# A two-layer diffusion backbone step: first modulation in fourths of the channels instead of halves

**Profile.** One profiled execution on the slowest core, in us unless ns is written; L12 is line 12 of the kernel. 1 busy time (PEld: TensorE's weight loads), 2 busy tenths in 40 slices (PEclk: granted clock), 3 DMA queues, 4 the chain that ended last, 5 costly groups with the idle time before them and its releaser, 6 DMA issues.

```text
span 1406.3 us, 17000 instructions
## 1 busy us (share of the span) xinstructions
PE 1349.5 (96%) x6717; PEld 1125.1 (80%) x6717; DVE 1134.7 (81%) x1031; ACT 811.2 (58%) x812; POOL 243.1 (17%) x338
## 2 busy tenths in 40 slices
PE   4999989999999999989999999999999999999995
PEld 3787557799999986788888888888888888888884
DVE  2697866567687656658999999999999999999997
ACT  4432764423232223355777777777777777777772
POOL 4000580000000013001999200000000000000101
PEclk9999999999999999989999999999999999999998
DMA  9967344854554437537899999999999999999991
GB/s 313 382 224 268 131 147 160 307 200 159 180 179 155 175 135 246 207 135 288 278 409 385 369 412 372 375 395 351 415 375 372 412 357 391 392 354 410 369 414 57
DMA packets 119239, 409.75 MB, mean 291 GB/s; under 512 B 8386, under 2 KB 31091, under 8 KB 102259
## 3 DMA queue, kind: packets, MB, share of 16 engines
q1 hardware_dynamic: 111376, 382.24, 71.8%
q0 software_dynamic: 6704, 23.14, 5.4%
q10 hardware_dynamic: 1074, 3.23, 0.6%
HBM read 398.58 MB, written 9.99 MB: 291 GB/s over the span
## 4 chain that ended last, share of the span: by engine, by line
PE 89%; POOL 4%; DVE 3%; DMA 1%; ACT 1%; issue 1%; SPq 0%; POOLq 0%; DVEq 0%; ACTq 0%
PE ps L1814 27%; PE ps L1816 27%; PE ps L1815 27%; PE ps L2195 1%; POOL xn L724 1%; DMA raw<-in_ada_w 1%; POOL o_rstd L722 1%; PE ps L1884 1%; PE ps L2096 1%; DVE ring_lo L1611 1%; POOL o_msq L720 1%; PE ps L2038 1%; PE ps L1860 1%; DMA gbc<-in_cache_v 1%; PE ps L1825 1%
## 5 line engine op out<-in xcount | busy, mean ns | idle before, releaser
L1611 DVE TENSOR_TENSOR ring_lo<-raw,ring_hi 128x2048 fp32r<-128x2048 f32 (+1 forms) x210 | 450.5, 2167 | 35.1 <-ACT ring_hi L1047 34.8
L1047 ACT ACTIVATE ring_hi<-raw 128x2048 fp32r<-128x2048 f32 (+1 forms) x210 | 381.3, 1820 | 122.4 <-PE ps L1816 116.8
L1814 PE MATMUL ps<-ring_hi,xe 128*128 128x512 f32 x536 | 212.1, 396 | 2.0 <-DVE xe L1671 1.1
L1816 PE MATMUL ps<-ring_lo,xe 128*128 128x512 f32 x536 | 209.7, 391 | 0.0
L1815 PE MATMUL ps<-ring_hi,xe 128*128 128x512 f32 x536 | 209.6, 391 | 0.0
L823 ACT ACTIVATE ring_hi<-raw 128x2048 fp32r<-128x2048 f32 x52 | 99.2, 1913 | 165.5 <-PE ps L1816 155.9
L1191 DVE TENSOR_TENSOR ring_lo<-raw,ring_hi 128x2048 fp32r<-128x2048 f32 x52 | 118.2, 2288 | 80.9 <-ACT ring_hi L823 80.7
L1611 DVE TENSOR_TENSOR ring_lo_more<-raw,ring_hi_more 128x2048 fp32r<-128x2048 f32 (+1 forms) x70 | 151.6, 2166 | 12.6 <-ACT ring_hi_more L1047 12.6
L1047 ACT ACTIVATE ring_hi_more<-raw 128x2048 fp32r<-128x2048 f32 (+1 forms) x70 | 127.4, 1820 | 39.1 <-PE ps L1816 37.8
L1814 PEld LDWEIGHTS ps<-ring_hi,xe 128*128 128x128 f32 x536 | 101.2, 189 | 22.5 <-DVE xe L1671 1.6
L1816 PEld LDWEIGHTS ps<-ring_lo,xe 128*128 128x128 f32 x536 | 101.1, 189 | 21.2
(11 more groups left out here) (325 smaller groups left out, 2447.9 us busy)
## 6 DMA issues: line engine op xcount, KB each, us to landing
raw<-in_w_gu_e SPq DMA_DIRECT2D x128, 1024.0 KB, 8.9
raw<-in_w_down_e SPq DMA_DIRECT2D x88, 1024.0 KB, 9.3
raw<-in_w_gu_e SPq DMA_DIRECT2D x64, 768.0 KB, 7.2
raw<-in_ada_w SPq DMA_DIRECT2D x40, 1024.0 KB, 5.7
raw<-in_w_gu SPq DMA_DIRECT2D x44, 512.0 KB, 4.8
raw<-in_w_qkv SPq DMA_DIRECT2D x12, 1024.0 KB, 9.9
raw<-in_w_down SPq DMA_DIRECT2D x11, 1024.0 KB, 5.1
raw<-in_ada_w SPq DMA_DIRECT2D x16, 512.0 KB, 13.3
```

The lines of the kernel that those rows point to most:

```text
L1047: act.activation(ehi[m % RINGM][:, 0:w], raw[:, (MOE_U0 + m) % RAW, 0:w], ACT.Copy).then_inc(hi_ready, 1)
L1611: dve.tensor_tensor(elo[m % RINGM][:, 0:w], raw[:, (MOE_U0 + m) % RAW, 0:w], ehi[m % RINGM][:, 0:w].bitcast(F32), ALU.subtract).then_inc(l ...
L1814: pe.matmul(out, l_hi, r_hi, start=first, stop=False)
L1816: return pe.matmul(out, l_hi, r_lo, start=False, stop=last)
```

**Timings so far.**

- time, median of 3 runs: 1411.51 us (1411.1 to 1412.07)
- the profiled execution: 1408.14 us, span 1406.3 us
- TensorE (PE) busy: 1349.5 us, 96%
- VectorE (DVE) busy: 1134.7 us, 81%
- ScalarE (ACT) busy: 811.2 us, 58%
- HBM read: 398.58 MB; 291 GB/s over the span with the writes
- granted TensorE clock, mean: 0.985

**Computes.**

```python
m = jax.nn.silu(cond) @ w + b                 # w: (1024, 6 * 1024), one per layer
s1, sc1, g1, s2, sc2, g2 = split(m, 6)        # for the prompt's condition and the sample's
h = rmsnorm(x, norm1_g_0) * (1.0 + sc1) + s1
q, k, v = split(h @ w_qkv, 3)                 # w_qkv: (1024, 3072); q, k of the sample are rotated
o = diff_attend(q, k, v, lam0)                # 8 heads, two softmaxes a head, cached keys and values
x = x + g1 * (rmsnorm(o, subln_g) * 0.8) @ w_o
x = x + g2 * swiglu(rmsnorm(x, norm2_g_0) * (1.0 + sc2) + s2)
...                                           # layer 1: Fourier mixing, then top-2-of-8 experts
```

**Change tried.** The stream begins with two modulation units for 256 channels of shift and scale ("quart": four 128-row blocks, two vectors, 256 columns) and a projection unit that fits them ("qk": two 128-row blocks by 1024 columns, queries only). Three more such groups follow; from the second on, the order of requests is first modulation half of the fourth, projection unit, second modulation half. x is requested tile by tile among them. The modulation of a fourth is read by TensorE between the tiles of the projection of the fourth before (`project_quarter`), and turned behind its second tile. The vectors for lambda are loaded and used later. Of the second modulation six units are folded by VectorE and the last two are multiplied by TensorE; both, and the reduction of the folded sums, come one projection unit earlier. The turn of the first head and its scores move into the last projection unit, into other PSUM banks and into buffers of their own in `fold0`. What is computed stays the same. The core of the diff:

```diff
@@ -57,14 +57,16 @@
 NU = len(FFN_UNITS)
-QKV_UNITS = [("qkv", n, kh) for kh in range(2) for n in range(2)] + [("qkv", n, kh) for n in range(2, 6) for kh in range(2)]
+QKV_UNITS = [("qk", q, 0) for q in range(4)] + [("qkv", n, kh) for n in range(2, 6) for kh in range(2)]
 ITEMS = HEADS * TILES
 FOLDED = (1, 4)
 BY_PE = tuple(g for g in range(1, 6) if g not in FOLDED)
-FOLD_QKV = {1: (0,), 2: (1,), 3: (2,), 5: (3,), 7: (4, 5), 9: (6, 7)}
-ROPE_AT = {3: 0, 4: 1, 6: 2, 8: 3}
-FIRST = 8
+FOLD_QKV = {2: (0,), 3: (1,), 7: (2, 3), 9: (4, 5)}
+FOLD_TO = {1: 6, 4: KC}
+FOLD_BASE = {1: 0, 4: 6}
+ROPE_AT = {4: 0, 5: 1, 6: 2, 8: 3}
+FIRST = 8 + KC - FOLD_TO[1]
 LATE = ITEMS - TILES
@@ -84,12 +86,18 @@
 def stream_before_experts():
-    s = [("half", 0, 0), ("half", 0, 1), ("half", 0, 2), ("half", 0, 3), QKV_UNITS[0],
-         ("half", 1, 0), ("half", 1, 1), QKV_UNITS[1], ("half", 1, 2), ("half", 1, 3)]
+    s = []
     for i, u in enumerate(QKV_UNITS):
-        if i >= 2:
+        if u[0] == "qk":
+            s.append(("quart", u[1], 0))
+            if u[1]:
+                s += [u, ("quart", u[1], 1)]
+            else:
+                s += [("quart", u[1], 1), u]
+        else:
             s.append(u)
         s += [("ada", 1, k) for k in FOLD_QKV.get(i - 2, ())]
+    s += [("ada", 1, k) for k in range(FOLD_TO[1], KC)]
     wo = [("wo", n, kh) for n in range(2) for kh in range(2)]
     s.append(wo[0])
     for i in range(ITEMS):
@@ -125,6 +133,8 @@
 LAST = N_EXP - 1
 TURN_K = 2
 TURN_X_K = 5
+MODS = 4
+TURNS = 1
 TURN_LAST_N = 2
 LAST_UNITS = 3
@@ -363,6 +373,7 @@
         obuf = xn
         yacc = xn
         waves = xn[:].rearrange("p t n -> p (t n)").rearrange("p (u t g k) -> p u t g k", u=2, t=TILES, g=4)
+        first_q_head, first_k_head = fold0[:, 0:TOK], fold0[:, TOK:TOK + HALF]
         folds = {1: (fold0[:], gbc[:].rearrange("p c n -> p (c n)")),
                  4: (fold0[:], h32[:].rearrange("p k n -> p (k n)")[:, 0:UNIT])}
         final_g = mrow[:, 0:2, :].rearrange("p a n -> p (a n)")
@@ -524,13 +542,15 @@
             for r, src in enumerate((t["c_ctx"], t["c"].rearrange("b n -> (b n)"))):
                 sp.dma_start(cvecs[8 * r:8 * r + 8, :], src.rearrange("(k p) -> k p", p=P)).then_inc(cvecs_loaded, 16)
+            x_rows = [t["x_prompt"].rearrange("b p n -> (b p) n")] + [
+                t["x_sample"].rearrange("b (t p) n -> t (b p) n", p=P)[k] for k in range(2)]
+            sp.dma_start(x[:, 0, :], x_rows[0]).then_inc(x_loaded[0], 16)
             for u, (kind, a, b) in enumerate(STREAM):
                 if u >= RAW:
                     slot_free(sp, u - RAW)
                 load(u % RAW, kind, a, b, (t["w_gu_0"], t["w_down_0"]))
-                if u == 0:
-                    sp.dma_start(x[:, 0, :], t["x_prompt"].rearrange("b p n -> (b p) n")).then_inc(x_loaded, 16)
-                    sp.dma_start(x[:, 1:3, :], t["x_sample"].rearrange("b (t p) n -> (b p) t n", p=P)).then_inc(x_loaded, 16)
+                if u in (1, 2):
+                    sp.dma_start(x[:, u, :], x_rows[u]).then_inc(x_loaded[u], 16)
             for m in range(NM):
                 slot = (MOE_U0 + m) % RAW
                 if m < RAW:
@@ -619,8 +638,6 @@
             pool.memset(mhalf[:], -0.5).then_inc(const_ready, 1)
             pool.memset(ones[:], 1.0).then_inc(const_ready, 1)
             load_first_bias()
-            for r, name in enumerate(("lambda_q1_0", "lambda_k1_0", "lambda_q2_0", "lambda_k2_0")):
-                pool.dma_start(lamv[:, r, :], t[name].partition_broadcast(P)).then_inc(lam_loaded, 16)
             for c in range(2):
                 for r in range(2):
@@ -685,12 +702,14 @@
             pool.wait_ge(const_ready, 2)
             norm_pool(0)
             load_bias(1)
+            for r, name in enumerate(("lambda_q1_0", "lambda_k1_0", "lambda_q2_0", "lambda_k2_0")):
+                pool.dma_start(lamv[:, r, :], t[name].partition_broadcast(P)).then_inc(lam_loaded, 16)
             for c, name in enumerate(("rope_cos", "rope_sin")):
                 pool.dma_start((cos, sin)[c][:], t[name].rearrange("(t p) n -> p t n", p=P)).then_inc(rope_loaded, 16)
             pool.dma_start(iota[:], t["iota"]).then_inc(route_loaded, 16)
             pool.dma_start(tri[:], t["tri"]).then_inc(route_loaded, 16)
             pool.dma_start(wr[:], t["w_router_1"].rearrange("(k p) n -> p k n", p=P)).then_inc(route_loaded, 16)
-            pool.wait_ge(modv_ready, 2)
+            pool.wait_ge(modv_ready, MODS)
             load_bias(2)
             pool.wait_ge(qkv_sb, 3 * 3 + 1)
             pool.dma_start(t["k_ctx"], kbuf[:, 0, :]).then_inc(ctx_stored, 16)
@@ -889,48 +914,73 @@
                 act.activation(ring_hi[:, QKV0, cols], raw[:, u % RAW, cols],
                                ACT.Copy).then_inc(hi_ready, 1)
+            def first_high(q, k):
+                act.wait_ge(h32_ready, 3 * q + k + 1)
+                act.wait_ge(h32_upper, 3 * q + k + 1)
+                part = (slice(None), slice(2 * q, 2 * q + 2), slice(k * P, (k + 1) * P))
+                act.activation(h_hi[part], h32[part], ACT.Copy).then_inc(hhi_ready, 1)
+            def first_modulate(q, k):
+                act.wait_ge(mod_a_ready, q + 1)
+                act.wait_ge(xb_sb, k + 1)
+                kc, cols = 2 * q + 1, slice(k * P, (k + 1) * P)
+                act.activation(h32[:, kc, cols], h32[:, kc, cols], ACT.Identity,
+                               scale=mod_a[:, 0, kc, COND[k]:COND[k] + 1],
+                               bias=modv[:, 0, 0, kc, COND[k]:COND[k] + 1]).then_inc(h32_upper, 1)
+                first_high(q, k)
+            def lambda_exp():
+                act.wait_ge(lam_sum, 2)
+                act.activation(lams[:, 2:4], lams[:, 0:2], ACT.Exp).then_inc(cond_tanh_lam_exp, 1)
+            first_square(0)
+            first_scaled(0)
+            keep_turned(0)
+            first_square(1)
+            first_scaled(1)
             first_split_hi(0)
...
+            first_modulate(0, 0)
+            first_split_hi(1)
+            first_square(2)
+            for k in (1, 2):
+                keep_turned(k)
+                first_modulate(0, k)
+            for q in range(1, MODS):
+                split_hi(QKV0 + q)
                 for k in range(TILES):
...
+                    first_modulate(q, k)
+                if q == 2:
+                    lambda_exp()
+            def keep_projected(n, k):
+                if n < 2:
+                    act.wait_ge(qkv_acc, 2 * k + n + 1) if k < 2 else act.wait_ge(unit_used, MODS)
+                elif k < 2:
+                    act.wait_ge(qkv_acc, 2 * n + k + 1)
+                else:
+                    act.wait_ge(unit_used, 2 * n + 2)
+                act.activation((qbuf, kbuf, v)[n // 2][:, k, (n % 2) * HALF:(n % 2 + 1) * HALF],
+                               ps[:, (n % 2) * 3 + k, :], ACT.Copy).then_inc(qkv_sb, 1)
+            def head_turned():
+                act.wait_ge(qkT_ps, 1)
+                act.activation(first_k_head, ps[:, 6, :], ACT.Copy).then_inc(kT_sb, 1)
+            for s in range(2, len(QKV_UNITS) + 1):
+                if s == MODS:
+                    for k in range(TILES):
+                        keep_projected(0, k)
+                if s + 2 < len(QKV_UNITS) + 1:
                     split_hi(QKV0 + s + 2)
...
+                if s == MODS:
                     for k in range(TILES):
...
+                        keep_projected(1, k)
+                if s > MODS and QKV_UNITS[s - 1][2] == 1:
+                    for k in range(TILES):
+                        keep_projected(QKV_UNITS[s - 1][1], k)
+                        if (s, k) == (len(QKV_UNITS), 0):
+                            head_turned()
             def exps(i):
@@ -1252,34 +1305,31 @@
                 dve.wait_ge(rstd_ready, 3 * n + 3)
                 dve.tensor_scalar(xn[:, 2, :], x[:, 2, :], rstd[:, n, 2:3], None, ALU.mult).then_inc(xn_last, 1)
...
+            def first_rows_out(q):
+                dve.wait_ge(ada_used, 2 * (q + 1))
+                dve.wait_ge(bias_loaded[0], 64)
+                cols = slice(q * P, (q + 1) * P)
+                dve.tensor_tensor(mrow[:, 0, cols], ps[:, 7, 0:P], mrow[:, 0, cols], ALU.add).then_inc(mrow_ready, 1)
+            def first_cols_out(q):
+                dve.wait_ge(modT_ps, q + 1)
+                src = ps[:, 7, 0:P].rearrange("p (j r) -> p j r", j=4)
+                qs = slice(2 * q, 2 * q + 2)
                 for v in range(2):
...
+                    ins = dve.tensor_copy(modv[:, 0, v, qs, :], src[:, 2 * v:2 * v + 2, 0:2])
                 ins.then_inc(modv_ready, 1)
...
+                dve.wait_ge(modv_ready, q + 1)
                 for c in range(2):
                     ins = dve.scalar_tensor_tensor(mod_a[:, 0, qs, c], modv[:, 0, 1, qs, c], 1.0,
...
+                                                   vecsT[:, 16 + 2 * q:18 + 2 * q], ALU.add, ALU.mult)
                 ins.then_inc(mod_a_ready, 1)
...
```

(215 more changed lines are left out.)

208 lines of the change are left out of this document (52 added, 156 removed).

**Estimate beforehand.** It took TensorE to be waiting on DMA (353 GB/s) up to 30.03 us, then full to about 137 us, then idling at attention's start; -5.7 - 4.9 + 6.4 + 1.2 = -3.0 us gave 1408.5 us, range 1403 to 1413.5.

**Effect.** The kernel needs nearly the same time, 0.25% more.

The changed kernel takes 1414.43 us (median of 20 runs, 1410.65 to 1419.9) against 1411.69 us of the kernel before (20 runs, 1409.35 to 1413.93) on the same chips: ratio 1.0025, 95% interval 1.0017 to 1.0033, so slower by 0.25% or 3.5 us. The profiled execution took 1413.55 us, with a span of 1411.7 us against 1406.3 us. The two traces thus show 5.4 us of difference; that of the kernel before is of an execution 3.6 us faster than its median (1408.14 us), that of the changed kernel 0.9 us.

What follows compares the result with a forecast made beforehand.

Steps and rivals of the forecast that it cites:

- earlier start: At the first projection: needs 4.5 MB instead of 6.5 MB; 2 MB less at 353 GB/s is 5.7 us earlier.
- waits at the start of attention gone: Behind the projections: TensorE's waits of 2.4, 0.9, 0.8 and 0.8 us should go, 4.9 us.
- work moved into the full stretch: While TensorE is full: modulation units +2.0, second modulation units +2.0, x's third tile +1.5, short turns +0.9; 6.4 us.
- stalls: At hand-overs between quarters, within one tile of 12 matmuls, under 3 us: 1.2 us added, an estimate.
- The failed step: Start of attention: cached keys requested a unit earlier because folded sums are read earlier; the 2.4 us wait should go.
- The other waits at the start of attention: Behind the projections: waits of 0.9, 0.8 and 0.8 us should go, first head's turn and scores lying inside the last projection.
- the 4.5 MB of the forecast: Data the first projection was claimed to need with fourths, instead of 6.5 MB.
- the 7.6 us forecast: In TensorE's full stretch: 6.4 us of added work and 1.2 us of stalls.
- +1.9: Up to the first head's turn: -5.7 us start, +6.4 us added work and +1.2 us stalls.
- what is won or lost here to reach the end unchanged: After the changed part: all later stages are fed in order, so time won or lost carries to the end.
- The rival that the prediction named: Hand-overs between quarters: chain does not fit behind one tile, 2.5 us more at each of three, about 1416 us; slower 0.21.

**Why the prediction was wrong.**

The forecast was 1408.5 us, 3 us faster, by a sum of -5.7 (earlier start), -4.9 (waits at the start of attention gone), +6.4 (work moved into the full stretch) and +1.2 (stalls). The kernel came out 0.25% slower, 1414.43 us.

**The main cause of the measured outcome is the wait of TensorE for the cached keys and values.** It grew from 2.4 to 7.2 us, and it moved from behind the last projection unit to a place with two tiles of that unit still to do. With head 0's part of the cache loaded early, which takes this wait away, the changed kernel fell by 5.8 us to 0.9984 of the time of the kernel before, and the kernel before by 3.1 us to 0.9978. With the weight requests held back that travel beside the cache the two came to 0.9973 and 0.9968. Either way the gap of 0.25% shrinks to about 0.05%, inside the intervals. What is left of it is not shown to be anything.

**The failed step is the sentence that the cache is requested a unit earlier and that therefore its wait goes.** It was the larger part of the 4.9 us that were to be won behind the projections. There the traces show 5.4 us lost instead: the changed kernel was 1.1 us ahead when it wanted the first head's turn, counted at equal work, and 4.3 us behind at the turn of the third head. The waits in between add up to 8.6 us against 4.8 us, 3.8 us more, and 1.6 us were lost to the clock. Three things were wrong in the step:

- The reading of the order. The reduction of the folded sums, which frees the buffer for the cache, moved up by one tile of TensorE's work (from behind the first tile of the last unit to behind the third tile of the unit before), not by a unit. The turn that needs the cache moved up by two tiles. By the traces the request came 4.0 us earlier and the need 6.8 us earlier, so the distance shrank from 5.3 to 2.6 us. A wait is the transfer less this distance: 7.6 - 5.3 = 2.3 us before, 9.6 - 2.6 = 7.0 us after, against 2.4 and 7.2 us in the rows.
- The transfer's own length was not asked for. It depends on what else is on the way: the last of the 1 MB of keys and values landed 9.6 us after its request beside the weights, and 4.7 us after it with the weight requests held back. The Trainium skill, page "DMA: Bandwidth & Descriptors", section "Queues, rings and completion order", says that each DMA engine goes round the queue rows that have work, a packet at a time. By that rule a request of GpSimd shares the engines with the weights of SyncE's queue that were asked for first, and the case agrees in that: 1.57 MB of the one and 3.12 MB of the other moved in the same 14 us, and holding the second back halved the time of the cache. In what order the packets went is not shown.
- The price of standing there. In the wait the granted clock fell, from 1.00 in the mean of 130 to 134 us to 0.51 in that of 134 to 138 us. The first turn and the tile behind it took 1.4 and 3.9 us, against 0.7 and 2.9 us in the changed kernel with the early load, where they did not wait: 1.6 us more.

**The other waits at the start of attention went only in part.** The two of 0.8 us went, but the one for the first head's map rose from 0.9 to 1.4 us. With the early load in both kernels, the changed kernel turned head 0 at 130.04 us and the kernel before at 137.91 us, and yet both turned the third head together, at 148.97 and 149.00 us. In these traces the waits from the end of the last projection tile on are alike, 3.1 and 3.2 us in sum. At that end the changed kernel was some 1.3 us ahead: its last projection matmul starts at 136.70 against 136.83 us, and the first head's turn and first scores, 0.7 and 0.4 us, were already done. What took this lead is the granted clock: from 145 to 148 us it was 0.51 there and 1.00 in the kernel before (the third number from the right; there it stayed at 1.00 up to 152 us). First the changed kernel, then the kernel before, both with the early load:

```profile
145.00:148.00 3.00, 3.00 (x12) 1.59 (x13) 2.19 (x6) 1.25 (x6) 0.00 (x0) 0.51 0.21 87
```

```profile
145.00:148.00 3.00, 2.12 (x16) 1.19 (x12) 2.83 (x6) 2.36 (x10) 0.00 (x0) 1.00 0.86 279
```

From the fifth item's scores to the third head's turn, the same instructions took 4.0 us (144.94 to 148.97) against 2.5 us (146.48 to 149.00). These are single traces, and why the clock fell in the one and not in the other is not shown.

The early scores also gain little by themselves. The row maxima of the first item are ready on VectorE at 134.6 us, but ScalarE's exponential starts at 137.61 us, since its order puts the evictions of the last projection tiles first. In these lines of the changed kernel with the early load, of VectorE and then ScalarE,

```profile
134.19 0.42 DVE L1474 TENSOR_REDUCE nmx<-ps 128x2 f32<-128x256 f32 x1 [2.63 <-PE ps L2046]
...
137.12 0.60 ACT L967 ACTIVATE v<-ps 128x512 f32<-128x512 f32 x1 [2.77 <-PE ps L1874]
137.61 0.36 ACT L996 ACTIVATE prob<-ps,nmx 128x128 f32<-128x128 f32 x1
```

the scores made early wait 3 us for nothing. Putting the turn and the scores back behind the unit (with the early load) changed the ratio from 0.9984 to 0.9978, no difference that can be told from noise.

**The start was right in kind and too small.** Forecast at 5.7 us, it was 9.9 us (30.03 to 20.14 us). The 2 MB of modulation weights less was only part. By the order of the requests the first matmul needs two of x's three tiles and not all of x, so 4.0 MB and not the 4.5 MB of the forecast (0.5 MB at 353 GB/s is 1.4 us, an estimate); the first tile's norm and turn lie ahead of the first modulation unit, and the turn of the third tile moved behind the first matmuls. How much each gives was not measured alone.

**The added work was about right.** By the first eviction of the keys (87.59 us before, 83.81 us after) 3.8 of the 9.9 us were left, so 6.1 us had been given back. In that stretch lie the turn of x's third tile (1.1 us), three short turns where one was, six modulation units where four were, a 2.3 us stall for a late unit, and a second start at the lower clock behind it. These two rows of ScalarE are the milestone, first before, then after:

```profile
87.59 1.55 ACT L932 ACTIVATE h<-ps 128x512 f32<-128x512 f32 x3
```

```profile
83.81 1.56 ACT L963 ACTIVATE h<-ps 128x512 f32<-128x512 f32 x3
```

At the first turn the lead was 1.1 us: it was wanted at 130.42 us with two tiles still behind it, 2 x 2.85 us, where the kernel before wanted it at 137.24 us with none. The stretch thus cost 9.9 - 1.1 = 8.8 us for the 7.6 us forecast. Up to there the sum was better than forecast (-1.1 against +1.9); all of the miss up to the start of attention lies in what comes behind. The third head's turn begins 4.3 us later than before:

```profile
150.66 0.30 PE L1961 MATMUL ps<-ident,xn 128*128 128x128 f32 x1
```

```profile
154.99 0.30 PE L2025 MATMUL ps<-ident,xn 128*128 128x128 f32 x1
```

The forecast also took what is won or lost here to reach the end unchanged. In the traces it moved by 2 us on the way, 1.5 us of it through the clock: behind the end of attention both kernels wait 4.3 and 1.8 us, and then the changed kernel was granted 0.60 and 0.54 from 260 to 264 us, and the kernel before 1.00 from 255 to 265 us. The changed kernel:

```profile
260.00:262.00 2.00, 2.00 (x10) 2.00 (x9) 1.42 (x2) 1.31 (x1) 0.00 (x0) 0.60 0.96 396
262.00:264.00 2.00, 2.00 (x8) 2.00 (x7) 1.64 (x1) 0.00 (x0) 0.00 (x0) 0.54 1.05 376
```

The turn of the rows ahead of this stretch begins 4.8 us later than before (252.21 against 247.43 us), the last products of the unit behind it 6.3 us later (266.78 against 260.47 us), and the span ends 5.4 us later. Over the 20 runs of each kernel the difference is 3.5 us, so not all that one pair of traces shows belongs to the change.

The rival that the prediction named, stalls of 2.5 us at each hand-over between fourths, was the wrong one: there is one such stall of 2.3 us in the first hand-over, and none of that size in the others. So the side that came out had been named, with a chance of 0.21, but for another reason than the one that held.

**What to carry to other kernels.**

When a consumer of a transfer is moved earlier, set the distance from request to need, in the engine's own order, against the time that this transfer takes with all that was requested before it; moving both "earlier" says nothing. A wait put into the middle of a matmul stream can cost more than its length: here 7.2 us of wait, and 1.6 us behind it at the lower clock. Time won at the start is real only when the next wait by an absolute arrival (here a buffer freed late in the stage) is won with it. And before two traces are compared at a milestone, set their granted clocks side by side: two executions can differ by 1.5 us at one place for that reason alone.

**What the runs showed of the hardware that was not expected.**

A 1 MB load in two requests of 512 KB landed 4.7 us after its second request with the weight requests held back (5.6 us in the kernel before with the same hold), 7.6 us after it in the kernel before, 9.6 us in the changed kernel and 12.1 us in the changed kernel with the first turn moved back, on the same queue and from the same instructions. Holding the weights back for these microseconds gained 0.32% in the kernel before (0.18% to 0.45%), where its wait was 2.4 us (0.17%); what gave the rest is open.
